# Queries and keys of differential attention projected with features on partitions, with halves made in SBUF one head ahead

## What was changed

The groups of queries (AQ) and keys (AK) are multiplied with features on partitions, as the gates are. For head 0 both halves are made from the banks; for heads 1 to 3 the whole numbers are kept, and during the head before ScalarE copies the upper half (steps 2 and 4) and VectorE subtracts the lower half in place (steps 4 and 6). All eight banks of the values (AV) are emptied twice, once by ScalarE as upper halves and once by VectorE as lower halves. The turns of queries and keys, and the splits of values inside `diff_phase`, are gone. The gates are loaded and the gated results written by block of 512 tokens, whole; buffers are placed anew.

```diff
+        def halved(g, b):
+            return g == AV or g in heads_across and b < HALF
+        def by_act(g, b):
+            return halved(g, b) or g not in gates and b % 2 == 0
+        def by_dve(g, b):
+            return halved(g, b) or g in gates or b % 2 == 1
...
-                        elif b % 2 == 0:
+                        elif by_act(g, b):
                             act.wait_ge(bank_done, early.made(8 * g + 7, b))
-                            nc.scalar.activation(into[g][:, b, :], ps[:, b, 0:n], ACT.Copy).then_inc(act_emptied, 1)
+                            nc.scalar.activation(upper_half(g, b) if halved(g, b) else into[g][:, b, :], bank_of(g, b),
+                                                 ACT.Copy, scale=scale_of(g)).then_inc(act_emptied, 1)
...
-                        elif b % 2:
+                        elif halved(g, b):
+                            dve.wait_ge(act_emptied, act_count(g, b))
+                            nc.vector.scalar_tensor_tensor(lower_half(g, b), bank_of(g, b), scale_of(g),
+                                                           upper_half(g, b).bitcast(F32), ALU.mult,
+                                                           ALU.subtract).then_inc(dve_emptied, 1)
+                        elif by_dve(g, b):
...
-                        if g in gates:
+                        if g in gates or g in heads_across:
                             f = slice((b // 2) * P, (b // 2 + 1) * P)
                             tok = slice((b % 2) * BANK, (b % 2 + 1) * BANK)
...
-    START, END = -2, NB + 13
+    START, END = 0, NB + 13
+    Q_HI, K_HI, Q_LO, K_LO = 2, 4, 4, 6
-    for h in range(A_HEADS):
-        plan[T * h - 1 if h else START] += [("nat", h, w, e) for w in range(2) for e in range(HALF)]
...
-                    sp.wait_ge(turned, number["nat", n // 2, 1, HALF - 1] + 1)
-                    sp.dma_start(gate_at(n), gate_tiles[n].rearrange("p (t c) -> p t c", c=P)).then_inc(gate_in[n // 2], 16)
+                    sp.wait_ge(scored, T * (n // 2 + 1))
+                    sp.dma_start(ak[:, n, :], gate_tiles[n]).then_inc(gate_in[n // 2], 16)
...
-                    if i == 1 and 0 <= h < A_HEADS:
-                        if h >= 2:
-                            act.wait_ge(pv_done, multiplied_all(2 * (h - 2) + 1))
-                        nc.scalar.activation(vv[:, h % 2, 0, :, :], av[:, :, h * P:(h + 1) * P], ACT.Copy).then_inc(v_hi, 1)
+                    if i in (Q_HI, K_HI) and h + 1 < A_HEADS:
+                        w = int(i == K_HI)
+                        if h >= 1:
+                            act.wait_ge(scored, T * h)
+                        nc.scalar.activation(row_hi(h + 1, w), row_of(h + 1, w), ACT.Copy).then_inc(rows_hi, 1)
...
-                    if i == 2 and 0 <= h < A_HEADS:
-                        dve.wait_ge(v_hi, h + 1)
-                        nc.vector.tensor_tensor(vv[:, h % 2, 1, :, :], av[:, :, h * P:(h + 1) * P],
-                                                vv[:, h % 2, 0, :, :].bitcast(F32), ALU.subtract).then_inc(v_lo, 1)
+                    if i in (Q_LO, K_LO) and h + 1 < A_HEADS:
+                        w = int(i == K_LO)
+                        dve.wait_ge(rows_hi, 2 * h + w + 1)
+                        nc.vector.tensor_tensor(row_lo(h + 1, w), row_of(h + 1, w), row_hi(h + 1, w).bitcast(F32),
+                                                ALU.subtract).then_inc(rows_lo, 1)
...
-                    if qb == 0:
-                        pe.wait_ge(nat_lo, 4 * (h + 1))
+                    if qb == 0 and h >= 1:
+                        pe.wait_ge(rows_lo, 2 * h)
...
-                                mm = nc.tensor.matmul(ps[:, score_bank(g) + 2 * m + e, :], nat[rows, 0, q, q_cols],
-                                                      nat[rows, 1, k, k_cols], start=(i == 0), stop=(i == 2))
+                                mm = nc.tensor.matmul(ps[:, score_bank(g) + 2 * m + e, :], half_of(h, 0, q)[rows, q_cols],
+                                                      half_of(h, 1, k)[rows, k_cols], start=(i == 0), stop=(i == 2))
```

More of the change, by code:

```diff
@@ L109, with __init__ @@
 class Host:
-    def __init__(self, ph, steps, alone, at, av_at, ath, atl, small, guest_lo, v_lo, scored, shifted, combined, turned,
+    def __init__(self, ph, steps, alone, at, av_at, ath, atl, small, guest_lo, two_heads, scored, shifted, combined, turned,
                  tl_done, pv_done, o_read, o_scaled, y_done, turns, products, rows, blocks, guest_rank):
@@ L116, in __init__ @@
         self.at, self.av_at, self.ath, self.atl, self.small = at, av_at, ath, atl, small
-        self.guest_lo, self.v_lo, self.scored, self.shifted, self.combined = guest_lo, v_lo, scored, shifted, combined
+        self.guest_lo, self.two_heads, self.scored, self.shifted, self.combined = guest_lo, two_heads, scored, shifted, combined
         self.turned, self.tl_done, self.pv_done, self.o_read = turned, tl_done, pv_done, o_read
@@ L473, in arrived, with first_project_phase @@
             eng.wait_ge(w_in[ch % size], 16 * (ch // size + (0 if ch % size < self.loaded() else 1)))
-def first_project_phase(nc, a, env, l, hh, hl, bq, bkv, aq, ak, av, cos_sin, qk_gain, early):
+def first_project_phase(nc, a, env, l, hh, hl, bq, bkv, aq, ak, first_hi, rows_lo, v_hi, v_lo, cos_sin, qk_gain, early):
     ps = env["ps"]
@@ L484, in first_project_phase @@
     C = G * K
-    into = {BQ: bq, BKV: bkv, GATE_A: ak, GATE_B: aq, AV: av, AQ: aq, AK: ak}
-    gates = (GATE_A, GATE_B)
+    into = {BQ: bq, BKV: bkv, GATE_A: ak, GATE_B: aq, AQ: aq, AK: ak}
+    gates, heads_across = (GATE_A, GATE_B), (AQ, AK)
     NH = B_HEADS + 2
@@ L511, in first_project_phase @@
         t2 = sb("r_t2", [P, BANK])
+        sb("first_room", [P, 2, S])
         ss = sb("r_ss", [P, T, NH])
-        rstd = sb("r_rstd", [P, T, NH])
-        def kept(g, b):
-            return b + 1 if g in gates else b // 2 + 1
+        rstd = ss
+        def halved(g, b):
[4 more added lines that the diff above has]
+            return halved(g, b) or g in gates or b % 2 == 1
         act_base, dve_base, tanh_base = {}, {}, {}
@@ L521, in first_project_phase @@
             act_base[g], dve_base[g], tanh_base[g] = na, nd, nt
-            if g in gates:
-                nd, nt = nd + 8, nt + 8
-            else:
-                na, nd = na + 4, nd + 4
+            na, nd = na + sum(by_act(g, b) for b in range(8)), nd + sum(by_dve(g, b) for b in range(8))
+            nt += 8 if g in gates else 0
         with Phase(nc) as ph:
@@ L532, in first_project_phase, with act_count, dve_count, scale_of @@
                  "ada_out", "squared", "summed", "powed", "own")]
+            def act_count(g, b):
+                return act_base[g] + sum(by_act(g, i) for i in range(b + 1))
+            def dve_count(g, b):
+                return dve_base[g] + sum(by_dve(g, i) for i in range(b + 1))
             def emptied_at(g, b):
-                if g in gates or b % 2:
-                    return dve_emptied, dve_base[g] + (b + 1 if g in gates else b // 2 + 1)
-                return act_emptied, act_base[g] + b // 2 + 1
+                return (dve_emptied, dve_count(g, b)) if by_dve(g, b) else (act_emptied, act_count(g, b))
+            def scale_of(g):
+                return HD ** -0.5 if g == AQ else 1.0
+            def bank_of(g, b):
+                return ps[:, b, :].rearrange("p (h c) -> p h c", c=P) if g == AV else ps[:, b, 0:columns[g][1]]
+            def upper_half(g, b):
+                return v_hi[:, :, b, :] if g == AV else first_hi[:, g - AQ, b * BANK:(b + 1) * BANK]
+            def lower_half(g, b):
+                return v_lo[:, :, b, :] if g == AV else rows_lo[g - AQ][:, b, :]
             @ph.sync
@@ L569, in empty @@
                 def empty(g):
-                    n = columns[g][1]
                     if g == AQ:
@@ L644, in empty @@
                                                            ALU.mult).then_inc(dve_emptied, 1)
-                        elif b % 2:
-                            dve.wait_ge(bank_done, early.made(8 * g + 7, b))
-                            nc.vector.tensor_copy(into[g][:, b, :], ps[:, b, 0:n]).then_inc(dve_emptied, 1)
+                        elif halved(g, b):
[4 more added lines that the diff above has]
+                        elif by_dve(g, b):
+                            dve.wait_ge(bank_done, early.made(8 * g + 7, b))
+                            if g == AQ:
+                                ins = nc.vector.tensor_scalar(into[g][:, b, :], bank_of(g, b), scale_of(g), None, ALU.mult)
+                            else:
+                                ins = nc.vector.tensor_copy(into[g][:, b, :], bank_of(g, b))
+                            ins.then_inc(dve_emptied, 1)
                 def weigh(u):
@@ L829, in heads_phase @@
         if host:
[L830 to L833, removed]
+            odd_hi, biases, v_hi, even_hi, rows = [host.at + o * S for o in (0, 8, 24, 40, 48)]
```

(74 more changed lines are left out.)

## The computation

```python
h = rms_norm(x, pre_norm_g[l])
proj = h @ w_in[l]
aq, ak, av, ag, bq, bk, bv, bg = jnp.split(proj, SPLIT_POINTS, axis=-1)
...
# differential attention: 4 heads, two sets of 64 features for queries and keys, 128 for values
sc = jnp.einsum('cbhqd,cbhkd->cbhqk', qblk, kt).astype(jnp.float32) + bias
p = jax.nn.softmax(sc, axis=-1)
a = p[0] - lam * p[1]
return jnp.einsum('bhqk,bhkv->bhqv', a.astype(vt.dtype), vt)
...
oa = rms_norm(oa, diff_subln_g[l]) * (1.0 - lam_init)
ya = oa.reshape(bn, s_len, A_WIDTH) * jax.nn.silu(ag)
```

## The kernel as it stood

| | |
|---|---|
| median of 3 runs | 2987.67 us |
| the profiled execution's own time, its span | 2988.63 us, 2986.1 us |
| mean granted clock of TensorE | 0.952 of full speed |
| busy: PE, DVE, ACT, POOL | 89%, 68%, 53%, 39% |
| differential attention, layer 0 and layer 1 | from about 339 us and from about 1143 us, some 150 us each |

### Its profile

How to read it: one execution, slowest core, us unless ns; L and a number is a source line. 1 busy time by engine, 2 the same in 40 slices (tenths; PEclk the granted TensorE clock), 3 DMA queues, 4 the chain that set the end, 5 groups by cost and what they waited for, 6 DMA issues and landing times. The chain is left out here.

```text
span 2986.1 us, 41560 instructions
## 1 busy us (share of the span) xinstructions
PE 2659.5 (89%) x14032; PEld 2089.9 (70%) x14032; DVE 2029.0 (68%) x4312; ACT 1568.0 (53%) x3035; POOL 1160.3 (39%) x987
## 2 busy tenths in 40 slices
PE   6999798899999997889999887997889898997887
PEld 5878565677878785666777675775667685775666
DVE  4473487798445626878975459997767459997766
ACT  4221376698432115758963327674854327674851
POOL 0100376565101004766631004982832004982841
PEclk9999998999999998999999999997989899997989
DMA  4443200100325421001032101110032110110022
GB/s 128 122 154 106 93 30 8 43 1 32 131 80 154 127 67 58 28 1 43 1 113 91 52 25 26 43 43 25 1 127 85 57 25 26 43 43 26 1 92 85
DMA packets 90751, 181.94 MB, mean 61 GB/s; under 512 B 12552, under 2 KB 27912, under 8 KB 90504
## 3 DMA queue, kind: packets, MB, share of 16 engines
q1 hardware_dynamic: 74124, 150.69, 15.6%
q10 hardware_dynamic: 16416, 28.61, 3.2%
HBM read 149.87 MB, written 33.33 MB: 61 GB/s over the span
## 5 line engine op out<-in xcount | busy, mean ns | idle before, releaser
L1397 POOL TENSOR_SCALAR a_prob<-a_prob,a_ratio 128x1024 f32<-128x1024 f32 x64 | 71.8, 1122 | 490.5 <-DVE a_ratio L1356 490.5
L2341 DVE TENSOR_SCALAR_CACHE_REDUCE select_rows<-masks,select_cuts 128x1024 bf16<-128x1024 int16 (+7 forms) x264 | 229.4, 872 | 0.2
L1855 PE MATMUL ps<-o_w_hi,hh 128*128 128x512 f32 x512 | 211.2, 412 | 10.0 <-DVE o_w_lo L1775 9.8
L1855 PE MATMUL ps<-o_w_lo,hh 128*128 128x512 f32 x512 | 206.4, 403 | 0.0
L1855 PE MATMUL ps<-o_w_hi,hl 128*128 128x512 f32 x512 | 205.8, 402 | 0.0
L1831 POOL TENSOR_TENSOR o_rstd<-o_rstd,nhalf 128x1 f32<-128x1 f32 x56 | 46.7, 834 | 387.3 <-DVE o_rstd L1712 228.9
L1068 POOL TENSOR_SCALAR b_prob<-b_prob,a_guest_small 128x1024 f32<-128x1024 f32 x128 | 144.2, 1126 | 128.1 <-DVE a_guest_small L1012 125.4
L1345 DVE CUSTOM_DVE_ANT_0 a_prob<-ps,a_bias 128x1024 f32<-128x1024 f32 x128 | 151.7, 1221 | 59.9 <-PE ps L1487 53.7
L751 PE MATMUL ps<-w_first,hh 128*128 128x512 f32 (+1 forms) x616 | 176.8, 373 | 10.0 <-DVE w_first L632 4.8
L1004 DVE CUSTOM_DVE_ANT_1 b_prob<-ps,a_guest_small 128x1024 f32<-128x1024 f32 x128 | 156.1, 1220 | 31.3 <-PE ps L1145 31.3
L987 DVE TENSOR_TENSOR a_attn_t_lo<-ps,a_attn_t_hi 128x512 fp32r<-128x512 f32 x256 | 163.8, 681 | 14.1 <-ACT a_attn_t_hi L934 13.6
(11 more groups left out here) (380 smaller groups left out, 8059.6 us busy)
## 6 DMA issues: line engine op xcount, KB each, us to landing
w_early<-in_w_in SPq DMA_DIRECT2D x108, 256.0 KB, 2.7
ada_w<-in_w_ada ACTq DMA_DIRECT2D x96, 256.0 KB, 2.7
w_raw<-in_w_in SPq DMA_DIRECT2D x78, 256.0 KB, 2.7
ak<-gates SPq DMA_DIRECT2D x32, 256.0 KB, 3.7
xcur<-aq SPq DMA_DIRECT2D x16, 512.0 KB, 4.5
y<-xcur SPq DMA_DIRECT2D x16, 512.0 KB, 3.8
a_bias<-bias_tiles SPq DMA_DIRECT2D x8, 960.0 KB, 4.9
bq<-in_w_out SPq DMA_DIRECT2D x12, 512.0 KB, 4.0
```

The source lines that it names most:

```text
L1855: mm = nc.tensor.matmul(o, lhs, rhs, start=(k == 0 and i == 0), stop=(k == K - 1 and i == 2))
L2341: spare_free[z] = mark(nc.vector.tensor_scalar(spare[:, z, 0:(qb + 1) * P], values, against, None, op, ALU.add, accum_out=column(count_of, ...
```

## Timing with the edit

Change in run time: -1.4%.

The kernel after takes 2944.61 us (median of 4 runs, 2943.89 to 2947.04) against 2987.68 us (2984.8 to 2992.1): 43 us less, a ratio of 0.9856 with a 95% interval of 0.9839 to 0.9873. The profiled execution has a span of 2942.2 us and a mean granted clock of 0.958.

What follows compares the result with a forecast made beforehand. The prediction took VectorE as the engine the others wait for in differential attention, except at the change of heads. Its terms, 39 + 1 - 5 = 35 us less, gave 2952 us, with 2936 to 2970 in 8 of 10 cases.

Steps and rivals of the forecast that it cites:

- The gap: Differential attention's change of heads: scores wait for queries and keys turned through two banks; 6.5 us off each, 39 us.
- The splits: Differential attention on VectorE: new query and key splits cost heads 1 and 2 2.4 us each, head 3 gains 2.4; 5 us more.
- The start: Start of differential attention: turns before first scores go, but bias lands no earlier; under 1 us per layer, 1 to 2 in all.
- The projection: Values' banks in the projection, read by both engines: eight lower halves nearly fill VectorE but keep up, no stall.
- The way to slower: Differential attention and projection: splits cost 4 us or more, TensorE stalls, gap moves to combined rows; 2998 us; slower: 0.04.

## Looking back

### Why the prediction was right

The measured time, 2944.6 us, lies in the stated range of 2936 to 2970, 7 us below the 2952 forecast; the gain was 43 us where 35 was forecast. The main cause of the 43 us is the gap at the change of heads. There the next head's queries and keys were turned on TensorE and taken off through two banks before its first scores. Leaving out only these turns for heads 1 to 3 in the kernel before, with nothing else of the change, gave 41 us (ratio 0.9862, interval 0.9845 to 0.9878).

**The gap.** The forecast said that at each change of heads the new head's scores wait for queries and keys turned through two banks, and took 6.5 us off each of six changes, 39 us. The mechanism was right and the term somewhat small: the six gaps shrank by 5.9 to 8.2 us, mean 7.2, 43.4 in all. The forecast read 7.1 from one place, against a row of 4.8 us, and then shaded it; the six places are 10.74 to 12.49 us before and 4.29 to 4.84 after. The chain is seen in the kernel before in the timeline of TensorE, ScalarE and VectorE, layer 1 (bracket: idle time before and who ended it):

```profile
1212.06 1.09 PE L1448 MATMUL ps<-ident,aq 128*128 128x128 f32 x8
...
1213.90 1.07 ACT L1275 ACTIVATE a_rows<-ps 128x512 fp32r<-128x512 f32 x2
...
1214.85 1.28 DVE L1323 SCALAR_TENSOR_TENSOR a_rows<-ps,a_rows 128x512 fp32r<-128x512 f32 x2
...
1215.59 1.97 PE L1448 MATMUL ps<-ident,ak 128*128 128x128 f32 x8 [2.44 <-DVE a_rows L1323]
1216.74 0.60 ACT L1275 ACTIVATE a_rows<-ps 128x512 fp32r<-128x512 f32 x1 [1.77 <-PE ps L1448]
...
1218.12 1.97 PE L1455 MATMUL ps<-ident,a_prob 128*128 128x128 f32 x8 [0.56 <-DVE a_rows L1323]
...
1219.74 0.78 PE L1471 MATMUL ps<-a_attn_t_hi,a_values 128*128 128x512 f32 x1
...
1220.74 0.63 PE L1473 MATMUL ps<-a_attn_t_hi,a_values 128*128 128x512 f32 x1
...
1222.33 1.66 PE L1487 MATMUL ps<-a_rows 64*128 64x512 f32 x12
```

The queries' banks must be empty before the keys' turns may begin, so TensorE, ScalarE and VectorE take turns at waiting. The turned probabilities of the last head and their products stand in TensorE's order behind this and ahead of the new scores, the last row of these. The eight turns of the queries took 1.09 us; those of the keys, after 2.44 us of idle time, 1.97, and the products 0.63 to 0.78 us in place of 0.40. The clock in this stretch and on either side of it, in the kernel before:

```profile
core 0: us, PE busy (x) PEld busy (x) DVE busy (x) ACT busy (x) POOL busy (x), PEclk, DMA share, GB/s
1207.00:1214.00 7.00, 6.13 (x38) 4.16 (x36) 6.35 (x12) 4.52 (x9) 6.83 (x5) 1.00 0.00 0
1214.00:1224.00 10.00, 7.85 (x35) 6.04 (x35) 4.86 (x10) 5.62 (x10) 4.92 (x4) 0.66 0.47 152
1224.00:1230.00 6.00, 6.00 (x44) 4.88 (x45) 5.23 (x11) 4.50 (x8) 2.94 (x2) 1.00 0.00 0
```

The granted clock, the column after POOL, is 0.66 in the gap, a mix of its two levels of 1.2 and 2.4 GHz, and 1.00 on either side. In the kernel after it stays at 1.00 over the same change of heads:

```profile
1170.00:1180.00 10.00, 8.12 (x49) 5.24 (x47) 9.76 (x18) 6.47 (x12) 8.25 (x9) 1.00 0.01 5
1180.00:1190.00 10.00, 9.07 (x62) 6.93 (x61) 8.96 (x21) 7.43 (x14) 9.39 (x7) 1.00 0.44 148
```

So the lower clock, seen after TensorE had waited 2.44 us, was a part of the gap; how much of the 7.2 us was not run by itself.

**The splits.** A split makes the lower half of 128x1024 numbers by a subtraction on VectorE. The forecast put it at 2.4 us, set the new ones against one of the values in every head before, let head 0 hide one of its two, and came to 5 us more in all: 2.4 us more in heads 1 and 2 of each layer, 2.4 less in head 3. The sign was right and the size too large. What splits did to the rows inside each head, layer 0 and layer 1, in us:

| head | the values' split of before | the two new splits | kernel after less kernel before |
|---|---|---|---|
| 0 | 2.2, 2.4 | 0.7, 1.6 | -0.9, -0.7 |
| 1 | 0.9, 0.9 | 2.8, 2.8 | +1.9, +1.9 |
| 2 | 1.7, 1.7 | 3.1, 3.2 | +1.5, +1.6 |
| 3 | 1.3, 1.3 | none | -1.3, -1.3 |

The balance is 2.7 us in both layers together. The values' split is what the rows lost when only the values' part of the change was made, which took 13 us off the kernel before. The new splits are what the rows lost when the twelve splits of queries and keys were left out of the kernel after, which took off another 15 to 18 us. In the profiled executions some 3 us of each of these two savings lie behind layer 1's differential attention, so the rows give the better price. A split lasts 1.22 us when GpSimd does not hold it up, and more when it does (last section); on the path it cost 1.2 us on average for the new ones and 1.5 for those of the values. That 5 came near 2.7 is in part luck: the splits added and those taken away were overpriced alike.

**The start.** The forecast gave 1 to 2 us in all and under 1 per layer, since the bias lands no earlier. That was right in kind, and too small for layer 1: the first shift now waits for the bias alone, in both layers. From the last emptied bank to the first shift are 7.65 and 7.52 us where there were 8.40 and 9.65, 0.8 and 2.1 us less. But the last bank of layer 0 is itself emptied 0.5 us later (333.39 against 332.89).

**The projection.** The forecast saw no stall from emptying the values' banks twice, and none shows: VectorE made layer 0's eight lower halves in 4.93 us, TensorE was busy for all of the 60 us around them (220 to 280), and up to the end of layer 0's projection the two kernels differ by 0.5 us in 333.

**The way to slower.** It had the vacated gap move to the pipeline of combined rows on GpSimd. It did not: in the kernel after, heads 1 and 2 last 37.7 and 39.7 us in layer 0 where they lasted 42.6 and 46.3. In layer 1 VectorE is busy 45.9 of 49 us from 1143 to 1192, and GpSimd 42.0.

The profiled executions differ by 43.9 us. The gaps (43.4), the splits (2.7 the other way) and the start (2.4) make 43.1 of them; no cause is shown for the remaining 0.8 us.

### What to carry to other kernels

A short chain that visits three engines costs far more than its work when it stands between two parts of a pipeline: here 2.66 us of VectorE's work on turned rows held the rows up by 7 us. Find such places by listing the pitch of the pipeline's slowest step and looking for outliers, measure several of them, and remove the chain by having the producer write the layout that the consumer wants. Price what goes into the pipeline instead by the shortest duration of the instruction and by what may hold it up, not by a mean of the two: the four values' splits of layer 1 had a mean of 2.14 us, and were one of 1.22 and three of 2.38 to 2.57.

### What the hardware showed that was not expected

VectorE's subtraction of 128x1024 with both inputs in SBUF takes 1.22 us when GpSimd's addition of two rows is just ending, and between 1.58 and 2.98 us when it starts inside that addition. Two splits of the kernel after, timeline of VectorE and GpSimd, layer 0:

```profile
386.92 2.40 POOL L1420 TENSOR_TENSOR a_prob<-a_prob 128x1024 f32<-128x1024 f32 x1
...
389.28 1.22 DVE L1410 TENSOR_TENSOR queries_lo<-aq,even_hi 128x1024 fp32r<-128x1024 f32 x1
390.98 1.12 POOL L1417 TENSOR_SCALAR a_prob<-a_prob,a_ratio 128x1024 f32<-128x1024 f32 x1 [1.66 <-DVE a_ratio L1375]
...
398.26 2.39 POOL L1420 TENSOR_TENSOR a_prob<-a_prob 128x1024 f32<-128x1024 f32 x1
...
398.76 2.98 DVE L1410 TENSOR_TENSOR keys_lo<-ak,even_hi 128x1024 fp32r<-128x1024 f32 x1
```

The first finds GpSimd at its very end and takes 1.22 us. The second starts 0.50 us after GpSimd's addition, which keeps its 2.39 us and ends at 400.65; the split ends at 401.74, 1.09 us later. So it seems to have done its work after the other had finished. When both start at the same moment, either can be stretched. In the kernel after it is GpSimd, in all four such pairs:

```profile
354.56 3.45 POOL L1420 TENSOR_TENSOR a_prob<-a_prob 128x1024 f32<-128x1024 f32 x1
...
354.56 1.22 DVE L1410 TENSOR_TENSOR queries_lo<-aq,a_odd_hi 128x1024 fp32r<-128x1024 f32 x1
```

With the values copied whole and split as before, and the rest of the change kept, it was VectorE in two of four such pairs:

```profile
1140.51 2.37 POOL L1428 TENSOR_TENSOR a_prob<-a_prob 128x1024 f32<-128x1024 f32 x1
...
1140.52 3.44 DVE L1418 TENSOR_TENSOR queries_lo<-aq,a_odd_hi 128x1024 fp32r<-128x1024 f32 x1
```

3.45 is 2.39 and 1.06 us, and 3.44 is 2.37 and 1.07. So the two go one after the other, and the wait stands inside the instruction's duration, not in the idle time before it. The values' splits of before show the same, here 2.40 us behind an addition that ends at 434.89:

```profile
432.50 2.39 POOL L1400 TENSOR_TENSOR a_prob<-a_prob 128x1024 f32<-128x1024 f32 x1
...
433.57 2.40 DVE L1390 TENSOR_TENSOR a_values<-av,a_values 128x1024 fp32r<-128x1024 f32 x1
```

The Trainium skill, "SBUF — State Buffer", section "Who interferes with whom", says that a VectorE instruction with two SBUF inputs contends with a GpSimd instruction that reads SBUF, and its section "Summary: rules for kernel authors" that the second of the two to issue blocks until the first has finished. The traces agree, with 1.22 us against 2.98 and 2.39 against 3.45. They agree too with the first section's rule that a VectorE instruction with at most one SBUF input, outside the modes that use both ports, does not contend: the row shifts, which read PSUM and one SBUF tensor, take 1.22 us beside GpSimd's additions as well, 1211 to 1227 ns over all 128. That the lock caused the difference was read from these overlaps and not tested by a run of its own.
